# Attention and compressed scores as three one-pass products of rounded parts and remainders

## The chip, the cores and the metric

The kernel runs on one core of one Trainium2 chip. The time of a run is the device time of that core in microseconds (us). Beside timed runs there is one profiled execution of the kernel before; all rows below are from it. The engines are called as the profile calls them: PE is TensorE (matmuls; PEld is its loading of weights), DVE VectorE, ACT ScalarE, POOL GpSimd, SP SyncE.

## What is computed

The program is a decoder trunk of two layers on 256 tokens of width 1024, in fp32. Each layer is a feed-forward half step, a token mixer and another feed-forward half step. The mixer of the first layer is sparse attention (NSA) with three branches, that of the second is forgetting attention (FoX). Both have 16 heads of width 64; NSA has 4 key and value heads, each shared by four query heads. The scores that the change is about, cut from the reference:

```
# NSA: q 256x16x64, three kinds of keys for 4 key heads; 15 compressed keys from blocks of 32 tokens
s_c = einsum('bqgrd,bngd->bgrqn', qc, k_cmp) * scale + head_bias(bucket(dist_c))   # compressed
s_s = einsum('bqgrd,bgqld->bgrql', qc, k_g)  * scale + bias_s                      # selected blocks
s_w = einsum('bqgrd,blgd->bgrql',  qc, k_w)  * scale + head_bias(bucket(dist_w))   # window
p = masked_softmax(s, mask);  o = einsum(p, v);  out = sum of gate * o over the branches
# FoX: 16 key heads, cq and cT are running sums of log forget gates
s = einsum('bqhd,bkhd->bhqk', qc, k) * scale + cq[..., None] - cT[:, :, None, :]
```

With 256 tokens the selected blocks and the window both reach over all earlier tokens, so either branch is a causal score of 256 queries against 256 keys.

## The kernel before, in words

**Products of weights.** A weight unit is a tile of 128 x 2048 fp32 that a DMA brings into a ring. ACT casts it to a rounded type of fp32 (`whi`, line 927 or 914) and DVE subtracts this from the original (`wlo`, line 1320 or 1303). Activations are split in the same way (`thi`, `tlo`). `three()` in lines 401 to 405 then adds three one-pass products in one PSUM bank: rounded by rounded, and each remainder by the other side's rounded part. On PE a matmul's stationary operand ("weights") is loaded first, up to 128 columns; the other operand streams through.

**Scores.** A head pair is an *item*: its two heads stand on the two halves of the 128 partitions of `qT` (queries) and `kT` (keys). `scores` (lines 604 to 615) loads the queries of one token tile and streams the keys up to that tile's end: 256 columns for the later 128 tokens, 128 for the earlier. The operands are plain fp32, and such a native matmul shows as two records. NSA has 16 items (8 pairs by 2 branches, `nsa_keys`, `nsa_values`), FoX has 8. Each item goes through PE as `scores`, `turn_probs` (six transposes) and `values`; `items` writes this sequence out, with the scores two items ahead of the values. DVE takes the maxima (`add_max`, line 1460, its result in `nmx`, line 1463), ACT the exponentials (line 1051) and the copies of the turned probabilities.

**Queries and keys.** They are transposed in *rounds* into the banks `tb[0]` and `tb[1]` in turn (`round_`, lines 584 to 594: eight transposes a round, line 592). Query rounds 8 to 11 and 16 to 19 hold two pairs each. `q_half` copies a round in two parts, ACT the first 256 columns (line 1044) and DVE the second (line 1442), which waits for ACT's. Key rounds 4 to 7 and 12 to 15 are copied by partition halves: ACT's `lower` (line 1040) takes the lower 64, DVE's `upper` the others, each as soon as the round is there. A round may begin when both copies of the round two before it are done (semaphores `s_ra`, `s_rd`).

**Compressed scores.** `cmp_layer2` makes 15 compressed keys and values for each key head. DVE copies the keys to `kcb` (line 1610, a block-diagonal tile with the zeros written at the start by POOL), multiplies the values by block masks (line 1614) and sets `s_kcb`. `cmp_scores` (lines 798 to 807) waits for that and does 8 pairs by 2 token tiles, 30 columns of `kcb` each; ahead of pair 4 it waits for the copies of rounds 10 and 11.

**The order around it.** Every engine's program is written out by hand. On PE, NSA's attention begins with `scores(0)`, a weight unit, `turn_probs(0)`, `cmp_layer2`, `scores(1)`, `scores(2)`, `values(0)`, rounds 10 and 11, `cmp_scores`, then `items`. On DVE `cmp_keys_values` (from line 1605) stands between the maxima of items 1 and 2. In FoX the order is rounds 16 and 17, their copies awaited, `scores(16)`, `scores(17)`, a weight unit, `turn_probs(16)`, `scores(18)`, `values(16)`, rounds 18 and 19, then `items`, which awaits the last copies at its start.

Of the kernel before, what the change touches and what calls it, by code (L numbers as in the profile page):

```python
# [101 lines left out]
def yoco_trunk(nc, x, norm_g, ffn_w_in, ffn_w_out, nsa_w_in, nsa_cmp_pos, nsa_cmp_w1, nsa_cmp_w2,  # L102
               nsa_w_out, rel_bias, kv_norm_g, fox_w_kvf, fox_b_f, fox_w_q, fox_w_out, final_g, out):
    ctx = ExitStack()
    with ctx:
# [21 lines left out]
        qT = sb("qT", [P, H // 2, SEQ])  # L127
        nat = sb("nat", [P, 4096])
        kT = sb("kT", [P, 8, SEQ])
# [17 lines left out]
        kcb = sb("kcb", [P, G, 2, NCMP])  # L147
# [19 lines left out]
        kd = nat[:, 0:4096].rearrange("p (t k g u d) -> p t k g u d", t=NT, k=4, g=G, u=2)  # L167
# [26 lines left out]
        gwlo = glo[:, :, :].rearrange("p a n -> p (a n)")  # L194
        onat = xn[:, :, :].rearrange("p t (h d) -> p t h d", h=H)
# [192 lines left out]
        def _(pe):  # L388
# [207 lines left out]
            def kv_round(r, kind, g0):  # L596
                round_(r, [lambda t, g=g: kd[:, t, kind, g].rearrange("p u d -> p (u d)")
                           for g in (g0, g0 + 1)])
# [5 lines left out]
            def scores(n, kidx, p):  # L604
# [302 lines left out]
        def _(act):  # L907
# [197 lines left out]
            def kv_copy(bank, kind, a, used):  # L1105
                act.wait_ge(s_used, used)
                act.mul(kd[:, 0, kind], bank[:, 0:KVD].rearrange("p (g d) -> p g d", d=DH).unsqueeze(2)
# [55 lines left out]
            for r in range(2):  # L1163
                lower(4 + r, kT[0:DH, 2 * r:2 * r + 2, :])
# [3 lines left out]
            for r in range(2):  # L1168
                lower(6 + r, kT[0:DH, 4 + 2 * r:6 + 2 * r, :])
# [58 lines left out]
            for i in range(2):  # L1228
                lower(12 + i, kT[0:DH, 2 * i:2 * i + 2, :])
            hi(U_KV + 6)  # L1230
            for i in range(2, 4):
                lower(12 + i, kT[0:DH, 2 * i:2 * i + 2, :])
# [56 lines left out]
        def _(dve):  # L1289
# [144 lines left out]
            def upper(r, dst):  # L1434

                dve.wait_ge(s_rt, r + 1)
# [458 lines left out]
```

## Time and profile before

| what | value |
| --- | --- |
| three timed runs, median (lowest, highest) | 1065.62 us (1064.27, 1069.48) |
| the profiled execution's own time | 1069.5 us |
| its span in the trace | 1067.5 us |
| PE busy | 98% of the span |
| DVE, ACT, POOL busy | 56%, 49%, 7% |
| mean granted PE clock | 0.989 of full speed |

The span is the stretch from the first to the last record of the trace; the profiled execution's time is 2 us longer and stands at the upper end of the timed runs. The page names engine, line and operation as `out<-in`, by the tiles' names in the program. A row's duration of one matmul goes from its start to its modelled end. Matmuls overlap, so what one of a chain of them costs is the distance of two starts, or the time of a group divided by its count. The granted clock (PEclk) is given as a share of full speed; its two levels are 1.2 and 2.4 GHz.

### The profile page before, as it was taken

The page shows a single profiled execution, that of the slowest core. Times are in us where ns is not written, and L with a number is a line of the kernel's source. Part 1 is how long each engine was busy: PE and PEld are TensorE (multiplying, and loading weights), DVE is VectorE, ACT ScalarE, POOL GpSimd, SP SyncE. Part 2 cuts the span into 40 slices and gives each one's busy share as a digit, 9 for nine tenths or more (in the row PEclk, how much of TensorE's full clock was granted, in tenths as well). Part 3 has the DMA queues.
Part 4 walks back from the last instruction along what each step waited for, and adds up shares of the span by engine and source line. Part 5 has one row for each costly group of instructions (what it writes and reads, how often), then busy time and mean ns, then how long its engine had stood idle before and what let it go on. Part 6 is the DMA issues. An engine that isn't in the chain of part 4 may idle for free.

```text
span 1067.5 us, 14133 instructions
## 1 busy us (share of the span) xinstructions
PE 1048.2 (98%) x5147; PEld 871.8 (82%) x5147; DVE 598.7 (56%) x832; ACT 525.7 (49%) x691; POOL 73.4 (7%) x108
## 2 busy tenths in 40 slices
PE   8999999999999999999999999999998999999997
PEld 7888888888788888888888788888887888888886
DVE  5554454777475564455466775445565556555444
ACT  7444434756475554434455544443465646334444
POOL 0040000000012000000000390000000000000000
PEclk9999999999899999999999999999999999999999
DMA  7776757447301365555545665555544136555541
GB/s 239 236 199 217 213 188 243 158 159 237 118 2 41 109 206 190 185 176 196 193 150 170 236 198 196 196 168 188 195 158 158 41 104 214 189 183 196 196 157 40
DMA packets 128709, 182.45 MB, mean 171 GB/s; under 512 B 5960, under 2 KB 100272, under 8 KB 128544
## 3 DMA queue, kind: packets, MB, share of 16 engines
q1 hardware_dynamic: 127040, 176.18, 49.9%
q0 software_dynamic: 1456, 5.72, 2.3%
q8 instruction: 24, 0.39, 0.2%
q14 instruction: 13, 0.11, 0.0%
q10 hardware_dynamic: 176, 0.05, 0.0%
HBM read 180.34 MB, written 1.59 MB: 170 GB/s over the span
## 4 chain that ended last, share of the span: by engine, by line
PE 96%; DVE 2%; ACT 1%; issue 1%; DMA 0%; ACTq 0%; DVEq 0%
PE inb L403 15%; PE inb L405 15%; PE inb L404 15%; PE acc L403 13%; PE acc L405 13%; PE acc L404 13%; PE inb L640 2%; PE acc L613 2%; PE tb L512 2%; PE tb L625 2%; PE inb L637 1%; PE tb L592 1%; PE acc L397 0%; PE tb L397 0%; DMA rel_s<-in_rel_bias 0%
## 5 line engine op out<-in xcount | busy, mean ns | idle before, releaser
L1320 DVE TENSOR_TENSOR wlo<-raw,whi 128x2048 fp32r<-128x2048 f32 x108 | 250.1, 2316 | 233.4 <-ACT whi L927 233.4
L927 ACT CAST whi<-raw 128x2048 fp32r<-128x2048 f32 x108 | 206.5, 1912 | 216.0 <-PE acc L405 117.8
L403 PE MATMUL inb<-whi,thi 128*128 128x512 f32 x720 | 281.8, 391 | 0.0
L405 PE MATMUL inb<-whi,tlo 128*128 128x512 f32 x720 | 280.6, 390 | 0.0
L404 PE MATMUL inb<-wlo,thi 128*128 128x512 f32 x720 | 280.3, 389 | 0.0
L405 PEld LDWEIGHTS inb<-whi,tlo 128*128 128x128 f32 x720 | 135.2, 188 | 28.5
L404 PEld LDWEIGHTS inb<-wlo,thi 128*128 128x128 f32 x720 | 135.3, 188 | 27.8
L403 PEld LDWEIGHTS inb<-whi,thi 128*128 128x128 f32 x720 | 135.2, 188 | 27.7
L1303 DVE TENSOR_TENSOR wlo<-raw,whi 128x2048 fp32r<-128x2048 f32 x55 | 129.5, 2358 | 46.0 <-ACT whi L914 45.8
L403 PE MATMUL acc<-whi,ghi 128*128 128x512 f32 x320 | 128.6, 402 | 0.0
L405 PE MATMUL acc<-whi,glo 128*128 128x512 f32 x320 | 125.2, 391 | 0.0
L404 PE MATMUL acc<-wlo,ghi 128*128 128x512 f32 x320 | 124.7, 390 | 0.0
L914 ACT CAST whi<-raw 128x2048 fp32r<-128x2048 f32 x55 | 105.3, 1920 | 10.5 <-PE acc L405 9.5
L980 ACT ACTIVATE sa<-inb,rstd 128x256 f32<-128x256 f32 x80 | 34.0, 471 | 139.2 <-PE inb L405 139.2
L403 PE MATMUL acc<-whi,thi 128*128 128x512 f32 x224 | 91.3, 408 | 4.5 <-DVE tlo L1350 3.2
L405 PE MATMUL acc<-whi,tlo 128*128 128x512 f32 x224 | 89.2, 398 | 0.0
L404 PE MATMUL acc<-wlo,thi 128*128 128x512 f32 x224 | 89.1, 398 | 0.0
L405 PEld LDWEIGHTS acc<-whi,glo 128*128 128x128 f32 x320 | 60.1, 188 | 12.9
L1367 DVE SCALAR_TENSOR_TENSOR gg<-inb,rstd,sa 128x256 f32<-128x256 f32 x80 | 35.4, 480 | 62.7 <-ACT sa L980 62.7
L404 PEld LDWEIGHTS acc<-wlo,ghi 128*128 128x128 f32 x320 | 60.3, 188 | 11.0
L403 PEld LDWEIGHTS acc<-whi,ghi 128*128 128x128 f32 x320 | 60.2, 188 | 10.9
L403 PEld LDWEIGHTS acc<-whi,thi 128*128 128x128 f32 x224 | 43.1, 193 | 15.4 <-issue 4.3
(231 smaller groups left out, 989.4 us busy)
## 6 DMA issues: line engine op xcount, KB each, us to landing
raw<-in_ffn_w_in SPq DMA_DIRECT2D x174, 512.0 KB, 4.7
raw<-in_ffn_w_out SPq DMA_DIRECT2D x88, 512.0 KB, 4.0
raw<-in_nsa_w_in SPq DMA_DIRECT2D x20, 512.0 KB, 4.1
raw<-in_fox_w_kvf SPq DMA_DIRECT2D x16, 512.0 KB, 4.6
raw<-in_nsa_cmp_w SPq DMA_DIRECT2D x8, 512.0 KB, 4.4
raw<-in_nsa_w_out SPq DMA_DIRECT2D x8, 512.0 KB, 4.9
raw<-in_fox_w_q SPq DMA_DIRECT2D x8, 512.0 KB, 4.2
raw<-in_fox_w_out SPq DMA_DIRECT2D x8, 512.0 KB, 4.4
```

The costliest lines, as they stand in the source:

```text
L403: pe.matmul(o, lh, rh, start=start, stop=False, skip_group_check=True)
L404: pe.matmul(o, lh, rl, start=False, stop=False, skip_group_check=True)
L405: return pe.matmul(o, ll, rh, start=False, stop=stop, skip_group_check=True)
L512: mm = pe.transpose(tb[0][:, k * SEQ + t * P:k * SEQ + (t + 1) * P], gg[:, t, k * P:(k + 1) * P], ident[:, :])
L613: mm = pe.matmul(acc[2 * (n % 2) + h][:, c0:c0 + keys], qT[rows, p, t * P:(t + 1) * P], kT[rows, kidx, 0:keys], start=True, stop=True)
L625: mm = pe.transpose(tb[h][:, i * P:(i + 1) * P], probs[:, n % 2, c:c + P], ident[:, :])
L914: act.copy(whi[u % RING][:, :], raw[u % RING][:, :]).then_inc(s_hi, 1)
L927: act.copy(whi[u % RING][:, :], raw[u % RING][:, :]).then_inc(s_hi, 1)
L980: act.activation(sa[:, t, :], banks[t][:, 0:FC], ACT.Silu, scale=rstd[:, t:t + 1]).then_inc(s_silu, 1)
L1303: dve.tensor_tensor(wlo[u % RING][:, :], raw[u % RING][:, :], whi[u % RING][:, :].bitcast(F32), ALU.subtract).then_inc(s_lo, 1)
L1320: dve.tensor_tensor(wlo[u % RING][:, :], raw[u % RING][:, :], whi[u % RING][:, :].bitcast(F32), ALU.subtract).then_inc(s_lo, 1)
L1367: dve.scalar_tensor_tensor(out=gg[:, t, :], in0=banks[t][:, FC:2 * FC], scalar=rstd[:, t:t + 1], in1=sa[:, t, :], op0=ALU.mult, op1=ALU.mu ...
```

## The change

`qT`, `kT` and `kcb` become the rounded type and hold the rounded part. New tiles `k_lo` and `kcb_lo` hold the remainders of the keys. The remainders of the queries lie for pairs 0 to 3 in `ghi` and `glo`, and for pairs 4 to 7 in a new tile `q_lo`. `scores` does three products for each head and token tile, heads in turn, so twelve matmuls an item in place of four; `cmp_scores` calls `three()` and has 48 matmuls in place of 16. For a round ACT now casts all 512 columns on all partitions (`key_hi` for `lower`, and `q_half`), and DVE subtracts the cast from the bank, 512 columns, after it (`key_lo` for `upper`, and `q_half`). The compressed keys' two copies become copy, subtraction, copy, subtraction, each subtraction waiting for its copy (`step`). `nat`, the staging tile of the keys ahead of the rounds, is halved and holds two kinds of keys at a time. One memset on POOL is added.

```
-                    for h in range(2):
-                        rows = slice(h * DH, (h + 1) * DH)
-                        mm = pe.matmul(acc[2 * (n % 2) + h][:, c0:c0 + keys], qT[rows, p, t * P:(t + 1) * P],
-                                       kT[rows, kidx, 0:keys], start=True, stop=True)
+                    tok = slice(t * P, (t + 1) * P)
+                    for i, (q, k) in enumerate([(qT[:, p, :], kT), (qT[:, p, :], k_lo), (qlo[p], kT)]):
+                        for h in range(2):
+                            rows = slice(h * DH, (h + 1) * DH)
+                            mm = pe.matmul(acc[2 * (n % 2) + h][:, c0:c0 + keys], q[rows, tok],
+                                           k[rows, kidx, 0:keys], start=i == 0, stop=i == 2)
...
-                        mm = pe.matmul(inb[1][:, c0:c0 + 2 * NCMP], qT[:, p, t * P:(t + 1) * P],
-                                       kcb[:, p // 2].rearrange("p u n -> p (u n)"), start=True, stop=True)
+                        tok = slice(t * P, (t + 1) * P)
+                        k_hi, k_low = [k[:, p // 2].rearrange("p u n -> p (u n)") for k in (kcb, kcb_lo)]
+                        mm = three(inb[1][:, c0:c0 + 2 * NCMP], qT[:, p, tok], qlo[p][:, tok], k_hi, k_low,
+                                   True, True)
...
-            def lower(r, dst):
+            def key_hi(r, c):
                 act.wait_ge(s_rt, r + 1)
-                act.copy(dst, tb[r % 2][0:DH, :]).then_inc(s_ra, 1)
+                act.copy(kT[:, c:c + 2, :].rearrange("p k n -> p (k n)"), tb[r % 2][:, :]).then_inc(s_ra, 1)
             def q_half(r, i):
                 act.wait_ge(s_rt, r + 1)
-                act.copy(qT[:, 2 * i, :], tb[r % 2][:, 0:SEQ]).then_inc(s_ra, 1)
+                act.copy(qT[:, 2 * i:2 * i + 2, :].rearrange("p k n -> p (k n)"), tb[r % 2][:, :]).then_inc(s_ra, 1)
...
-            def upper(r, dst):
-                dve.wait_ge(s_rt, r + 1)
-                dve.tensor_copy(dst, tb[r % 2][DH:P, :]).then_inc(s_rd, 1)
+            def key_lo(r, c):
+                dve.wait_ge(s_ra, r + 1)
+                dve.tensor_tensor(k_lo[:, c:c + 2, :].rearrange("p k n -> p (k n)"), tb[r % 2][:, :],
+                                  kT[:, c:c + 2, :].rearrange("p k n -> p (k n)").bitcast(F32),
+                                  ALU.subtract).then_inc(s_rd, 1)
             def q_half(r, i):
-                dve.wait_ge(s_rt, r + 1)
                 dve.wait_ge(s_ra, r + 1)
-                dve.tensor_copy(qT[:, 2 * i + 1, :], tb[r % 2][:, SEQ:2 * SEQ]).then_inc(s_rd, 1)
+                dve.tensor_tensor(qlo2[i].rearrange("p k n -> p (k n)"), tb[r % 2][:, :],
+                                  qT[:, 2 * i:2 * i + 2, :].rearrange("p k n -> p (k n)").bitcast(F32),
+                                  ALU.subtract).then_inc(s_rd, 1)
...
                 for u in range(2):
-                    dve.tensor_copy(kcb[u * DH:(u + 1) * DH, :, u, :],
-                                    inb[1][u * DH:(u + 1) * DH, 0:GN].rearrange("p (g n) -> p g n", g=G))
+                    rows = slice(u * DH, (u + 1) * DH)
+                    step(dve.tensor_copy(kcb[rows, :, u, :], inb[1][rows, 0:GN].rearrange("p (g n) -> p g n", g=G)))
+                    dve.tensor_tensor(kcb_lo[rows, :, u, :], inb[1][rows, 0:GN].rearrange("p (g n) -> p g n", g=G),
+                                      kcb[rows, :, u, :].bitcast(F32), ALU.subtract)
...
-            pool.memset(kcb[:, :, :, :], 0.0).then_inc(s_const, 1)
+            pool.memset(kcb[:, :, :, :].bitcast(F32), 0.0)
+            pool.memset(kcb_lo[:, :, :, :].bitcast(F32), 0.0).then_inc(s_const, 1)
```

On PE, where the last query round, the compressed scores and the first scores of `items` follow each other, there stands before:

```order
L592 MATMUL tb<-ident,xn 128x128 x8
L805 MATMUL inb<-kcb,qT 128x30 x16
L613 MATMUL acc<-kT,qT 128x256 x2
L613 MATMUL acc<-kT,qT 128x128 x2
L625 MATMUL tb<-ident,work 128x128 x6
```

and now, from the last of the sixteen token tiles of the compressed scores on:

```order
L408 MATMUL inb<-kcb,qT 128x30
L409 MATMUL inb<-kcb_lo,qT 128x30
L410 MATMUL inb<-kcb,q_lo 128x30
L620 MATMUL acc<-kT,qT 128x256 x2
L620 MATMUL acc<-k_lo,qT 128x256 x2
L620 MATMUL acc<-kT,glo 128x256 x2
L620 MATMUL acc<-kT,qT 128x128 x2
L620 MATMUL acc<-k_lo,qT 128x128 x2
L620 MATMUL acc<-kT,glo 128x128 x2
L632 MATMUL tb<-ident,work 128x128 x6
```

Each matmul of before has become three in its own place; the steps around them keep their order.

On DVE, the compressed keys between the maxima of items 1 and 2 (lines 1460 and 1463, `low` is the tile of the masked values), before:

```order
L1463 TENSOR_SCALAR nmx<-mx 128x4
L1610 COPY kcb<-inb 64x4x15 x2
L1614 TENSOR_TENSOR low<-inb,blkmask 120x512 x2
L1460 ISA work,mx<-acc,bias 128x256
L1460 ISA mx 128x1
```

and now:

```order
L1475 TENSOR_SCALAR nmx<-mx 128x4
L1623 CAST kcb<-inb 64x4x15
L1624 TENSOR_TENSOR kcb_lo<-inb,kcb 64x4x15
L1623 CAST kcb<-inb 64x4x15
L1624 TENSOR_TENSOR kcb_lo<-inb,kcb 64x4x15
L1628 TENSOR_TENSOR low<-inb,blkmask 120x512 x2
L1472 ISA work,mx<-acc,bias 128x256
L1472 ISA mx 128x1
```

Two subtractions stand between the copies now, ahead of the masked values and of item 2's maxima.

## Rows read from the trace of the kernel before

**Rows 1.** Page: busy us (share) xinstructions by engine; the chain's shares by engine.

```profile
PE 1048.2 (98%) x5147; PEld 871.8 (82%) x5147; DVE 598.7 (56%) x832; ACT 525.7 (49%) x691; POOL 73.4 (7%) x108
...
PE 96%; DVE 2%; ACT 1%; issue 1%; DMA 0%; ACTq 0%; DVEq 0%
```

**Rows 2.** Chain in order of time (start us, us, what), 318 to 325, NSA items.

```profile
319.59 0.91 PE inb L824 x2
320.50 0.85 PE acc L613 x8
...
322.33 0.45 PE inb L640 x4
...
323.45 0.85 PE acc L613 x8
```

**Rows 3.** Timeline, PE: start us, us, engine line op out<-in; one-pass products.

```profile
238.37 0.39 PE L404 MATMUL inb<-wlo,thi 128*128 128x512 f32 x1
238.60 0.39 PE L405 MATMUL inb<-whi,tlo 128*128 128x512 f32 x1
238.82 0.28 PE L403 MATMUL acc<-whi,fhi 128*60 128x256 f32 x1
238.94 0.28 PE L404 MATMUL acc<-wlo,fhi 128*60 128x256 f32 x1
```

**Rows 4.** Lines by form and line 613's instructions, PEld: busy, mean ns; min/median/max.

```profile
L404 PEld LDWEIGHTS acc<-wlo,fhi 128*128 128x128 f32 x32 | 6.0, 188 | 1.4
L404 PEld LDWEIGHTS acc<-wlo,fhi 128*60 128x60 f32 x32 | 4.2, 132 | 0.1
...
L404 PEld LDWEIGHTS acc<-tlo,ghi 128*16 128x16 f32 x8 | 0.8, 94 | 0.1
...
L613 PEld LDWEIGHTS acc<-kT,qT x192: 182/187/335, 268.8 to 839.7; 64*128 64x128 f32 x192
```

**Rows 5.** Timeline, PE, 281 to 290: compressed scores, in brackets idle before and releaser.

```profile
281.39 1.97 PE L805 MATMUL inb<-kcb,qT 128*128 128x30 f32 x16 [0.15 <-DVE low L1614]
285.43 2.84 PE L805 MATMUL inb<-kcb,qT 128*128 128x30 f32 x16 [2.06 <-DVE qT L1442]
288.20 1.65 PE L613 MATMUL acc<-kT,qT 64*128 64x256 f32 x8
```

**Rows 6.** Timeline, DVE and ACT, 279.5 to 285.3: compressed keys and last query copies.

```profile
279.58 0.45 DVE L1610 COPY kcb<-inb 64x60 f32<-64x60 f32 x2
280.05 1.29 DVE L1614 TENSOR_TENSOR low<-inb,blkmask 120x512 f32<-120x512 f32 x2
...
284.08 0.62 ACT L1044 COPY qT<-tb 128x256 f32<-128x256 f32 x2
284.53 0.75 DVE L1442 COPY qT<-tb 128x256 f32<-128x256 f32 x2 [1.14 <-ACT qT L1044]
```

**Rows 7.** Lines by form, ACT and DVE: busy us, mean ns, idle before.

```profile
L1040 ACT COPY kT<-tb 64x512 f32<-64x512 f32 x8 | 4.2, 579 | 3.7 <-PE tb L592 3.6
...
L1350 DVE TENSOR_TENSOR tlo<-inb,thi 128x512 fp32r<-128x512 f32 x8 | 5.5, 686 | 6.6 <-ACT thi L965 6.5
```

**Rows 8.** Windows: us, busy (x) of PE PEld DVE ACT POOL, PEclk, DMA, GB/s.

```profile
281.00:286.20 5.20, 2.98 (x27) 2.67 (x25) 3.04 (x15) 2.21 (x7) 0.00 (x0) 1.00 0.01 2
286.20:293.10 6.90, 6.90 (x35) 5.71 (x35) 1.71 (x10) 1.26 (x3) 0.00 (x0) 0.51 0.01 2
300.00:334.00 34.00, 33.94 (x275) 28.48 (x274) 27.73 (x133) 25.37 (x66) 9.35 (x9) 1.00 0.01 1
822.10:829.00 6.90, 6.90 (x37) 5.93 (x33) 2.82 (x13) 2.23 (x6) 0.00 (x0) 0.51 0.47 150
```

**Rows 9.** Timeline, PE, FoX: the first scores, and those behind the weight unit.

```profile
811.40 1.58 PE L613 MATMUL acc<-kT,qT 64*128 64x256 f32 x16 [0.60 <-ACT qT L1044]
...
821.71 1.27 PE L613 MATMUL acc<-kT,qT 64*128 64x256 f32 x8 [2.40 <-issue]
```

**Rows 10.** Chain in order of time, FoX, 823 to 830: values, then scores.

```profile
824.88 0.85 PE inb L640 x4
...
827.44 1.58 PE acc L613 x8
```

More of the change, by code:

```diff
@@ L126, in yoco_trunk @@
         gg = sb("gg", [P, NT, FC])
-        qT = sb("qT", [P, H // 2, SEQ])
-        nat = sb("nat", [P, 4096])
-        kT = sb("kT", [P, 8, SEQ])
+        qT = sb("qT", [P, H // 2, SEQ], F32R)
+        q_lo = sb("q_lo", [P, H // 4, SEQ], F32R)
+        nat = sb("nat", [P, 2048])
+        kT = sb("kT", [P, 8, SEQ], F32R)
+        k_lo = sb("k_lo", [P, 8, SEQ], F32R)
         vx = sb("vx", [P, NT * H // 2 * VP])
@@ L146, in yoco_trunk @@
         blkmask = sb("blkmask", [HN, 8])
-        kcb = sb("kcb", [P, G, 2, NCMP])
+        kcb = sb("kcb", [P, G, 2, NCMP], F32R)
+        kcb_lo = sb("kcb_lo", [P, G, 2, NCMP], F32R)
         epst = sb("epst", [P, 1])
@@ L165, in yoco_trunk @@
         rel_s = sb("rel_s", [NB, H])
-        kd = nat[:, 0:4096].rearrange("p (t k g u d) -> p t k g u d", t=NT, k=4, g=G, u=2)
+        kd = nat[:, :].rearrange("p (t k g u d) -> p t k g u d", t=NT, k=2, g=G, u=2)
         vd = vx[:, 0:NT * 4 * VP].rearrange("p (t a i n) -> p t a i n", t=NT, a=2, i=2)
@@ L194, in yoco_trunk @@
         gwlo = glo[:, :, :].rearrange("p a n -> p (a n)")
+        qlo = [ghi[:, 0, :], ghi[:, 1, :], glo[:, 0, :], glo[:, 1, :]] + [q_lo[:, p, :] for p in range(H // 4)]
+        qlo2 = [ghi[:, :, :], glo[:, :, :], q_lo[:, 0:2, :], q_lo[:, 2:4, :]]
         onat = xn[:, :, :].rearrange("p t (h d) -> p t h d", h=H)
@@ L596, in kv_round @@
             def kv_round(r, kind, g0):
-                round_(r, [lambda t, g=g: kd[:, t, kind, g].rearrange("p u d -> p (u d)")
+                round_(r, [lambda t, g=g: kd[:, t, kind % 2, g].rearrange("p u d -> p (u d)")
                            for g in (g0, g0 + 1)])
@@ L1106, in kv_copy @@
                 act.wait_ge(s_used, used)
-                act.mul(kd[:, 0, kind], bank[:, 0:KVD].rearrange("p (g d) -> p g d", d=DH).unsqueeze(2)
+                act.mul(kd[:, 0, kind % 2], bank[:, 0:KVD].rearrange("p (g d) -> p g d", d=DH).unsqueeze(2)
                         .broadcast_to([P, G, 2, DH]), rstd[:, 0:1])
@@ L1163, in _ @@
             for r in range(2):
-                lower(4 + r, kT[0:DH, 2 * r:2 * r + 2, :])
+                key_hi(4 + r, 2 * r)
             hi(U_NSA + 7)
@@ L1168, in _ @@
             for r in range(2):
-                lower(6 + r, kT[0:DH, 4 + 2 * r:6 + 2 * r, :])
+                key_hi(6 + r, 4 + 2 * r)
             hi(U_NSA + 9)
@@ L1228, in _ @@
             for i in range(2):
-                lower(12 + i, kT[0:DH, 2 * i:2 * i + 2, :])
+                key_hi(12 + i, 2 * i)
             hi(U_KV + 6)
             for i in range(2, 4):
-                lower(12 + i, kT[0:DH, 2 * i:2 * i + 2, :])
+                key_hi(12 + i, 2 * i)
             hi(U_KV + 7)
@@ L1534, in kv_copy @@
                 dve.wait_ge(s_used, used)
-                dve.tensor_scalar(kd[:, 1, kind], bank[:, 0:KVD].rearrange("p (g d) -> p g d", d=DH)
+                dve.tensor_scalar(kd[:, 1, kind % 2], bank[:, 0:KVD].rearrange("p (g d) -> p g d", d=DH)
                                   .unsqueeze(2).broadcast_to([P, G, 2, DH]), rstd[:, 1:2], None, ALU.mult)
@@ L1586, in _ @@
             for r in range(2):
-                upper(4 + r, kT[DH:P, 2 * r:2 * r + 2, :])
+                key_lo(4 + r, 2 * r)
             windows(1)
@@ L1592, in _ @@
             for r in range(2):
-                upper(6 + r, kT[DH:P, 4 + 2 * r:6 + 2 * r, :])
+                key_lo(6 + r, 4 + 2 * r)
             lo(U_NSA + 9)
@@ L1706, in _ @@
             for i in range(2):
-                upper(12 + i, kT[DH:P, 2 * i:2 * i + 2, :])
+                key_lo(12 + i, 2 * i)
             step(dve.tensor_scalar(fcor, fcor, -1.0, None, ALU.add))
@@ L1718, in _ @@
             for i in range(2, 4):
-                upper(12 + i, kT[DH:P, 2 * i:2 * i + 2, :])
+                key_lo(12 + i, 2 * i)
             lo(U_KV + 7)
```

## The prediction, made before the changed kernel ran

> **What bounds the kernel now.** The page's engine line and its chain come first [rows 1]: PE is busy 98% of the span and makes up 96% of the chain, DVE 2%, ACT 1%. So a microsecond counts only where PE's queue grows, shrinks or stands still. Next come the two attention parts, in the chain by time, in PE's timeline and in windows with the granted clock. Over 34 us of NSA items PE is busy 33.94 us [rows 8], and the chain goes from values to scores without leaving PE [rows 2]: there a shorter score step pays in full. PE stands still in three places near the change: 2.06 us before the second half of the compressed scores, waiting for DVE's query copies [rows 5], and 0.60 us and 2.40 us in FoX [rows 9]. Behind two of these holes the granted clock is 0.51, the lower level of 1.2 GHz, from 286.2 to 293.1 and from 822.1 to 829.0 [rows 8]. At that level four value records take 0.85 us instead of 0.45 us [rows 2, 10].
>
> **Attention scores (24 items).** Removed: four native fp32 matmuls an item, eight records, 0.85 us [rows 2]. Added: twelve one-pass matmuls. What may limit them is the stream of key columns or the load of the query weights.
>
> The stream: two native records of 512 columns take 0.91 us [rows 2], 0.89 ns a column; a one-pass 512-column product takes 0.23 us [rows 3], 0.45 ns. Before, one head streams 2 x (256 + 128) = 768 columns x 0.89 = 0.68 us. Both heads in turn would take 1.37 us, so the 0.85 us shows them side by side, with 0.17 us for first load and drain. After, a head streams 3 x 384 = 1152 columns x 0.45 = 0.52 us; with the 0.17 us that is 0.69 us, 0.16 us less.
>
> The load: every record loads its own weights. Load records last 94, 132 and 188 ns for 16, 60 and 128 columns [rows 4], 0.84 ns a column, so 128 columns cost about 107 ns whatever is streamed. Values stream 65 columns (0.06 us by the rate above), yet come every 0.45/4 = 0.11 us [rows 2]; sixteen records of 30 columns took 1.97 us, some 0.12 us each [rows 5]. A load thus hides only behind a product that is as long. A one-pass product of 256 columns comes every 0.12 us [rows 3]; one of 128 columns would be shorter than its load. Six pairs: 3 x 0.12 + 3 x 0.11 = 0.69 us, plus 0.17 us, less 0.05 us because the last product streams half as long: 0.81 us.
>
> I take a gain of 0.02 us an item, between 0.16 us (stream alone) and a loss of 0.06 us (0.12 us for each pair and nothing gained at the end), because the value rows are the nearest to a short product with a full load. Over 24 items: 0.5 us gained, bounds 3.8 us gained and 1.5 us lost.
>
> A rule speaks for more. The Trainium skill ("FP8 and Floating Point Precision", TensorE Precision Notes) says that true FP32 takes four passes; three instead would save a quarter of the stream, 24 x 0.17 = 4.1 us, where the load-limited sum gives 0.5 us. Two records at 0.89 ns a column agree with four passes at 0.45 ns, so the trace bears out the count; the load is what it leaves out. Another rule speaks against the change: the Trainium skill ("TensorE: Matmul & The Clock Gate", Part 3, The mechanism) says that loads overlap running matmuls only in another row group. Then each product would stand behind its own load, and an item would grow to 3 x (0.11 + 0.12) + 3 x (0.11 + 0.06) + 0.17 = 1.37 us, 12 us more over 24. By the same rule the native item would take 2 x (0.11 + 0.23) + 2 x (0.11 + 0.11) + 0.17 = 1.29 us; it takes 0.85 us, so the trace refutes it here.
>
> **Compressed scores.** Sixteen native matmuls (32 records of 30 columns) become 48 one-pass ones, all load-limited. Three things come on top of each other.
> - DVE makes the compressed keys with two copies, 0.45 us together [rows 6]. With two subtractions between them, each waiting for its copy, I take twice that, 0.5 us more (0.4 to 0.7 us). Behind them on DVE stand the values' block masks, on which PE starts, and the maxima of item 2, on which ACT's exponentials and then its query copies wait: 0.5 us later all of it.
> - The last query rounds. Before: ACT copies 256 columns twice (from 284.08, 0.62 us), DVE twice (until 285.28) [rows 6]. After: ACT rounds 512 columns twice, 0.58 us each [rows 7], and DVE subtracts 512 columns twice, 0.69 us each [rows 7], the first only behind the first rounding: 284.08 + 0.58 + 0.04 + 2 x 0.65 = 286.0. That is 0.7 us more (0.5 to 0.9 us) on PE's wait.
> - The first 24 records (2.7 us) lie beside this wait: 16 took 1.97 us of a stretch that lasts from 281.4 to 285.4. The second 24 do not. At the full clock they take 2.7 us against 1.8 us, at the lower one 24 x 0.21 = 5.1 us against the 2.84 us seen [rows 5]; the clock fell 0.8 us after the earlier sixteen began.
>
> So the second half begins at 285.43 + 1.2 = 286.6, by then at the lower clock, and ends at 291.7 instead of 288.3: 3.4 us later. What the items then do at the lower clock was 4.8 us before (288.3 to 293.1). If it rises as long after the scores begin again, the 3.4 us stay; if at the same moment, 1.4 us at half pace are left instead of 4.8 us, and 1.7 us come back. I take 3.4 us, since with the added records PE has only streamed 30 columns at a time for longer before. Bounds: 1.7 us, and 5.1 us if the low stretch is 3.4 us longer.
>
> **FoX queries.** Rounds 16 and 17 get the same casts and subtractions. PE waits only for round 16, but for DVE's part: 0.6 us of idle time becomes 0.58 + 0.04 + 0.69 us of copying in place of about 0.9 us, 0.4 us more (0 to 0.6 us). It passes on: these scores, the maxima, ACT's exponentials, the next weight unit and DVE's query chunk all follow, and end the 2.40 us wait [rows 9]. Rounds 18 and 19 are covered by the 1.58 us of scores at 827.44 [rows 10]: the second cast and its subtraction end at about 828.8, the scores at 829.0. Without this cover they cost about 0.3 us.
>
> **At no cost.** Eight key rounds: ACT's copies had 512 columns already, 0.58 us [rows 7]; DVE's become subtractions of 0.69 us that wait for ACT's cast, 0.6 us later. The matmul units between these rounds and PE's first use hide it; without them it would be 0.6 us twice. One more memset on POOL lies at the start, where PE doesn't wait for that count. The smaller staging tile writes its second pair of kinds where the first was turned long before, and no wait is added.
>
> **The sum.** -0.5 + 3.4 + 0.4 = +3.3 us. The profiled execution took 1069.5 us (span 1067.5 us), so the same execution would take 1072.8 us. It is as long as the longest of the three timed runs and 3.9 us over their median of 1065.62 us. On the median I put the same difference: **1068.9 us**. About 0.5% (5.3 us) is what a measurement of this kernel can tell from no change, so this counts as the same.
>
> **Rivals.**
> - *Stream-limited scores.* If one-pass loads hide better than the native ones seen, the items gain 3.8 us to 4.1 us, and the compressed scores cost their lower bound: 1065.6 - 4.0 + 1.7 + 0.4 = 1063.7 us; with loads at half price the compressed part costs nothing and it is about 1060 us. Against: a 128-column load lasts 188 ns in one-pass products and 187 ns (median) in native ones [rows 4].
> - *Slow narrow products* (the other side). No row shows a one-pass product under 256 columns. Nearest upper price: both records of a native matmul, 2 x 0.89 ns x 128 = 0.23 us instead of 0.11 us, three pairs an item: +0.35 us, 24 items: +8.3 us, 1077.2 us. It decides from about 0.15 us a product on.
> - *A longer low clock.* Scores and compressed records stream fewer columns in the same time than before. If the clock stays at the lower level over more items, each further 3.4 us cost 1.7 us; two to three such stretches in NSA and one in FoX give +5 to +7 us: about 1075 us. For it: it stayed low 6.9 us twice [rows 8]. Against: at 0.51 the items themselves brought it back both times.
> - *Heads in turn.* If accumulating products of two heads do not run side by side, an item takes 12 x 0.11 + 0.17 = 1.5 us: +16 us, 1085 us. Against: they did in native form.
>
> **How the numbers follow.** Forecast 0.49, own range 1066 to 1071 us. Stream-limited 0.14, of it 0.06 faster by over 0.5%. Longer low clock 0.17, of it 0.14 slower. Slow narrow products 0.17 and heads in turn 0.03, both slower. A twentieth of all lies in the forecast's slow end. So faster 0.06, slower 0.14 + 0.17 + 0.03 + 0.05 = 0.39, within 0.5% the 0.55 that are left. The range must reach the two middle rivals: 1063 to 1079 us; beyond it are the turn-taking heads, the half-price loads and the worst of the narrow products and the clock.
>
> **What would show it.** In the changed profile: twelve score records an item in 0.78 to 0.88 us; a pitch near 0.11 us for the 128-column and 30-column products; PE's wait before the second compressed half ending near 286.6; that half taking about 5 us at the lower clock, and the clock coming back between 293 and 297; PE's first FoX wait near 1.0 us. Wrong if the narrow products come every 0.06 us or every 0.2 us, if the low stretches differ in number or length from before by more than one, or if the two heads' records no longer start together.

## The result, and the profile after

With the prediction on record, the changed kernel ran four times: 1070.59, 1070.78, 1084.94 and 1085.48 us. The median, 1077.86 us, lies between two groups, where no execution is; the kernel before took 1065.71 us (four runs, 1064.27 to 1069.48). The ratio on record is 1.0105, with a 95% interval of 1.0075 to 1.0135. Twelve more executions of the same kernel (experiment 1) gave nine from 1067.30 to 1071.44 us and three from 1083.30 to 1084.66 us. Of all sixteen, eleven are short, with a mean of 1069.7 us, and five are long, at 1083.3 to 1085.5 us; none of the 82 executions of the kernel before is over 1069.51 us. The ratios of the later runs leave out some of the long executions, those more than 1.5% above a kernel's fastest, and keep others, so means of the short group and counts of the long one stand beside the ratios.

The profiled execution is a short one: 1070.59 us, span 1068.5 us, 1.0 us longer than the span of before. The page's engine line and its chain by engine answer to [rows 1]:

```profile
PE 1050.9 (98%) x5259; PEld 877.3 (82%) x5259; DVE 598.4 (56%) x834; ACT 527.7 (49%) x691; POOL 73.5 (7%) x109
PE 97%; DVE 1%; ACT 1%; issue 0%; DMA 0%; ACTq 0%; DVEq 0%
```

PE bounds as before. In the chain by time (start us, us, what) the twelve score records of an item take what the eight took in [rows 2]:

```profile
320.07 0.84 PE acc L620 x12
...
321.88 0.45 PE inb L647 x4
...
323.91 0.84 PE acc L620 x12
```

In PE's timeline (start us, us, engine line op out<-in) one such group reads, from its second pair on:

```profile
298.87 0.29 PE L620 MATMUL acc<-k_lo,qT 64*128 64x256 f32 x2
298.99 0.29 PE L620 MATMUL acc<-kT,q_lo 64*128 64x256 f32 x2
299.11 0.23 PE L620 MATMUL acc<-kT,qT 64*128 64x128 f32 x2
299.17 0.28 PE L620 MATMUL acc<-k_lo,qT 64*128 64x128 f32 x2
299.28 0.28 PE L620 MATMUL acc<-kT,q_lo 64*128 64x128 f32 x2
299.49 0.77 PE L632 MATMUL tb<-ident,work 128*128 128x128 f32 x5
```

Each row is a pair, one matmul of either head. The pairs of 256 columns come 0.12 us apart, the pitch of a single product of 256 columns in [rows 3], so the two heads run side by side. The first pair of 128 columns is followed after 0.06 us, the second after 0.11 us; the three and the end take from 299.11 to 299.49. The loads show why the short pairs gain little. In another item they come 0.11 us apart for 256 and for 128 columns alike (PEld's timeline, 320.00 to 320.56):

```profile
320.23 0.19 PEld L620 LDWEIGHTS acc<-kT,glo 64*128 64x128 f32 x2
320.34 0.19 PEld L620 LDWEIGHTS acc<-kT,qT 64*128 64x128 f32 x2
320.45 0.20 PEld L620 LDWEIGHTS acc<-k_lo,qT 64*128 64x128 f32 x2
```

The compressed scores, PE's timeline with idle time and its releaser in brackets, answer to [rows 5]:

```profile
281.87 0.28 PE L408 MATMUL inb<-kcb,qT 128*128 128x30 f32 x1 [0.62 <-DVE low L1628]
...
282.56 0.26 PE L408 MATMUL inb<-kcb,qT 128*128 128x30 f32 x1
...
285.09 0.37 PE L408 MATMUL inb<-kcb,qT 128*128 128x30 f32 x1
...
286.59 0.37 PE L408 MATMUL inb<-kcb,qT 128*128 128x30 f32 x1 [0.70 <-DVE q_lo L1452]
...
291.06 0.37 PE L408 MATMUL inb<-kcb,qT 128*128 128x30 f32 x1
...
291.79 0.58 PE L620 MATMUL acc<-kT,qT 64*128 64x256 f32 x2
```

Line 408 begins every third product: 0.69 us for six, 0.115 us each, at the full clock (281.87 to 282.56), and 4.47 us for 21, 0.21 us each, at the lower one (286.59 to 291.06). The first half begins at 281.87 (281.39 before), the second at 286.59 (285.43), and item 3's scores follow at 291.79 (288.20). What PE waits for stands in the timelines of DVE and ACT, as in [rows 6]. DVE:

```profile
279.56 0.21 DVE L1623 CAST kcb<-inb 64x60 fp32r<-64x60 f32 x1
...
280.52 1.29 DVE L1628 TENSOR_TENSOR low<-inb,blkmask 120x512 f32<-120x512 f32 x2
...
285.15 1.29 DVE L1452 TENSOR_TENSOR q_lo<-tb,qT 128x512 fp32r<-128x512 f32 x2 [1.29 <-ACT qT L1053]
```

And ACT:

```profile
284.56 1.04 ACT L1053 CAST qT<-tb 128x512 fp32r<-128x512 f32 x2
```

The windows (us, busy time and count of PE, PEld, DVE, ACT, POOL, then the granted clock, DMA share, GB/s), as in [rows 8]:

```profile
283.30:297.00 13.70, 13.00 (x71) 12.32 (x71) 3.91 (x15) 3.98 (x11) 0.00 (x0) 0.50 0.00 1
300.00:334.00 34.00, 33.87 (x315) 29.10 (x314) 27.60 (x133) 25.59 (x67) 8.35 (x7) 1.00 0.01 2
826.00:832.90 6.90, 6.90 (x40) 6.10 (x41) 3.56 (x14) 3.75 (x9) 0.00 (x0) 0.51 0.34 115
```

The lower level, 1.2 GHz, now lasts from 283.3 to 297.0, 13.7 us, where it lasted 6.9 us; in FoX one such stretch of 6.9 us is there as before. The first scores of FoX and those behind the weight unit, as in [rows 9]:

```profile
814.20 0.39 PE L620 MATMUL acc<-kT,qT 64*128 64x256 f32 x2 [1.01 <-ACT qT L1053]
...
824.49 0.39 PE L620 MATMUL acc<-kT,qT 64*128 64x256 f32 x2 [2.36 <-issue]
```

### The profile page after: what moved, and what is told of

Read it like the earlier page. It is cut to its first block, busy times and chain, and to the rows that moved or that the text cites. A ratio compares the mean times of both kernels' runs of the same rounds, so it can differ in the third digit from the quotient of the medians.

```text
span 1068.5 us, 14352 instructions
## 1 busy us (share of the span) xinstructions
PE 1050.9 (98%) x5259; PEld 877.3 (82%) x5259; DVE 598.4 (56%) x834; ACT 527.7 (49%) x691; POOL 73.5 (7%) x109
## 4 chain that ended last, share of the span: by engine, by line
PE 97%; DVE 1%; ACT 1%; issue 0%; DMA 0%; ACTq 0%; DVEq 0%
PE inb L408 16%; PE inb L410 15%; PE inb L409 15%; PE acc L408 13%; PE acc L410 13%; PE acc L409 13%; PE acc L620 2%; PE inb L647 2%; PE tb L632 2%; PE tb L517 2%; PE inb L644 1%; PE tb L597 1%; PE acc L402 1%; PE tb L402 0%; DMA rel_s<-in_rel_bias 0%
```

## The experiments

Two questions were open: where the steady 3 us come from, and what sets an execution on the long path. Theory A puts the long executions down to the lower clock, which the one-pass items don't end; its rivals are in the expectations. Every ratio is against the kernel before, run on the same chip.

**1. The changed kernel again** (no edit).

> The changed kernel once more, to see how its times spread. Four executions took 1070.6, 1070.8, 1085.0 and 1085.5 us, with mean granted clocks of 0.987, 0.988, 0.973 and 0.974. Theory A (clock): the times fall into groups again, and in each execution the time lost against the shortest one is half of the extra time spent at the lower level, so about 14.5 us more for 0.0135 less mean clock; in a long execution the lower clock lasts through more of the attention items. Theory B (work): the change costs some 3 to 4 us by what PE waits for and does at either clock, and the long executions are chance; then the before kernel on the same chip should now and then show such a time too.

Measured: nine executions from 1067.30 to 1071.44 us, mean 1069.43 us, and three at 1083.30, 1083.96 and 1084.66 us; before 1066.51 us in the mean (35 executions, 1063.69 to 1069.51). Ratio 1.0038 [1.0013, 1.0064]. The profiled execution is a long one, 1083.96 us with a mean clock of 0.973. Its windows:

```profile
283.80:324.80 41.00, 39.44 (x211) 36.08 (x212) 17.60 (x80) 16.07 (x40) 0.68 (x1) 0.50 0.00 1
325.00:345.00 20.00, 20.00 (x184) 17.07 (x183) 15.99 (x76) 14.68 (x37) 7.47 (x7) 1.00 0.01 2
```

Its chain in order of time, inside the first of them:

```profile
304.37 1.48 PE acc L620 x12
305.85 1.47 PE tb L632 x6
...
310.63 1.48 PE acc L620 x12
```

The clock falls at 283.8 us and stays at the lower level for 41.0 us, through most of the NSA items. That is 0.5 us later than in the short execution, and another place in the program: there it falls within the first half of the compressed products, here 0.3 us behind it, while PE waits for the query remainders. PE's timeline:

```profile
283.22 0.26 PE L410 MATMUL inb<-kcb,glo 128*128 128x30 f32 x1
285.36 0.36 PE L408 MATMUL inb<-kcb,qT 128*128 128x30 f32 x1 [1.87 <-DVE q_lo L1452]
```

PE is busy for 39.44 us of the 41.0 us: behind this wait it does not stand idle, it streams at half pace, and an item's scores take 1.48 us instead of 0.84 us. Against the short execution that is 27.3 us more at the lower level, half of which is 13.7 us; the two times differ by 13.4 us (1083.96 and 1070.59 us). Two smaller differences nearly cancel: the long execution reached the compressed scores 1.2 us earlier (280.63 against 281.87) and has one more low stretch of 3.4 us late in FoX, from 860.6 us. So the clock accounts for this long execution to about a microsecond, and the other four have mean granted clocks like it (0.973 to 0.977, the short ones 0.986 to 0.992). Theory B falls: it cannot be chance, since the kernel before never shows it.

**2. One-pass attention scores, native compressed scores.** The tile `kcb` is plain fp32 again.

```
-                        mm = three(inb[1][:, c0:c0 + 2 * NCMP], qT[:, p, tok], qlo[p][:, tok], k_hi, k_low,
-                                   True, True)
+                        mm = pe.matmul(inb[1][:, c0:c0 + 2 * NCMP], qT[:, p, tok].bitcast(F32),
+                                       kcb[:, p // 2].rearrange("p u n -> p (u n)"), start=True, stop=True)
...
-                    step(dve.tensor_copy(kcb[rows, :, u, :], inb[1][rows, 0:GN].rearrange("p (g n) -> p g n", g=G)))
-                    dve.tensor_tensor(kcb_lo[rows, :, u, :], inb[1][rows, 0:GN].rearrange("p (g n) -> p g n", g=G),
-                                      kcb[rows, :, u, :].bitcast(F32), ALU.subtract)
+                    dve.tensor_copy(kcb[rows, :, u, :], inb[1][rows, 0:GN].rearrange("p (g n) -> p g n", g=G))
```

> The attention scores stay three one-pass products; the compressed scores are 16 native matmuls again, of the rounded queries and fp32 keys, and the two subtractions of the compressed keys are gone. Left out: the query remainders' part of the compressed scores. Theory A: what keeps the clock low for long is the items with one-pass scores, so executions over 1078 us occur here as well, and the short ones lie near 1067 us (0.7 us for the query rounds, 0.4 us in FoX, less 0.5 us in the scores). Theory A': it is the 48 narrow compressed products that make the fall long, and then every execution lies near 1067 us. Theory B: near 1067 us.

Measured: ten executions from 1066.53 to 1069.40 us, mean 1067.34 us, 0.8 us over before (1066.51), and two at 1080.75 and 1082.32 us. Ratio 1.002 [0.9995, 1.0045]. The profiled one is a long one (1080.75 us), with this window:

```profile
285.00:322.50 37.50, 37.11 (x200) 33.84 (x200) 16.56 (x79) 15.47 (x38) 0.02 (x1) 0.50 0.00 1
```

Without the 48 narrow products the long executions are still there; A', as put, falls. And without them the steady loss is 0.8 us instead of 2.9 us: some 2.1 us of it are these products, with the two subtractions on DVE that go with them.

**3. Native attention scores, one-pass compressed scores.**

```
-                    for i, (q, k) in enumerate([(qT[:, p, :], kT), (qT[:, p, :], k_lo), (qlo[p], kT)]):
-                        for h in range(2):
...
+                    for h in range(2):
+                        rows = slice(h * DH, (h + 1) * DH)
+                        mm = pe.matmul(acc[2 * (n % 2) + h][:, c0:c0 + keys], qT[rows, p, tok].bitcast(F32),
+                                       kT[rows, kidx, 0:keys].bitcast(F32), start=True, stop=True)
```

> The compressed scores stay 48 one-pass products; the attention scores are native fp32 matmuls again, four an item, on the rounded queries and keys. Left out: the remainders' part of the attention scores. The rounds and their subtractions stay. Theory A: the native scores bring the clock back after two or three stretches of 3.4 us, so no execution is over 1075 us; all lie at 1068 to 1071 us. Theory A' (narrow compressed products): two groups again, the upper over 1078 us. Theory B: 1069 to 1070 us, one group.

Measured: twelve executions from 1067.64 to 1072.73 us, mean 1069.51 us, none long; 3.0 us over before, ratio 1.0027 [1.0017, 1.0037]. The window of the profiled one:

```profile
282.10:295.80 13.70, 12.62 (x60) 11.38 (x61) 3.84 (x14) 3.87 (x11) 0.00 (x0) 0.50 0.01 2
```

The steady loss of 3 us stands without the one-pass attention scores, so these have no visible part in it. Beside experiment 2 it splits into some 2.1 us for the compressed products and 0.8 us for what both kernels keep, the rounds' casts and subtractions in NSA and FoX. The clock of the profiled execution stays low as long as in the short one of the changed kernel; that the native items bring it back each time is told by the times and by the mean granted clocks, 0.988 to 0.992 in all twelve.

**4. The last query rounds copied earlier.**

On ACT, then on DVE:

```
-            exps(2)
             q_half(10, 2)
             q_half(11, 3)
+            exps(2)
...
-            output(0, 0, 1, True)
             q_half(10, 2)
             q_half(11, 3)
+            output(0, 0, 1, True)
```

> The changed kernel with one step moved: ACT rounds query rounds 10 and 11 ahead of item 2's exponentials, and DVE subtracts them ahead of the output of item 0, so that PE's wait before the second half of the compressed scores (0.7 us idle at 286.6 in the profile of after) goes, and the second half begins about 2 us earlier. If the wait makes the clock fall, it does not fall near 283 us and the time is 1064 to 1066 us in all executions. If the narrow products themselves make it fall, the clock falls at about the same place, the second half takes 5 us all the same, and the gain is 1 to 2 us in the short executions, with long executions as before.

Measured: ten executions from 1065.29 to 1070.03 us, mean 1067.04 us, and two at 1081.79 and 1082.45 us; ratio 1.0003 [0.9991, 1.0016]. In the window behind the fall:

```profile
283.20:296.80 13.60, 13.60 (x74) 12.99 (x74) 4.39 (x16) 3.67 (x10) 0.00 (x0) 0.50 0.00 1
```

PE is busy throughout, the wait before the second half is gone, and the short executions gain 2.4 us. The clock falls at 283.2 us all the same, within the first half, so that wait does not cause it. A wait of 0.62 us ahead of the first half (281.26 to 281.88) is still there; whether the clock falls without any wait is left to experiment 11. Two executions are long without the wait, too.

**5. Native scores in items 3 to 6 only.**

```
+                    if 3 <= n <= 6:
+                        for h in range(2):
+                            rows = slice(h * DH, (h + 1) * DH)
+                            mm = pe.matmul(acc[2 * (n % 2) + h][:, c0:c0 + keys], qT[rows, p, tok].bitcast(F32),
+                                           kT[rows, kidx, 0:keys].bitcast(F32), start=True, stop=True)
+                        continue
```

> The changed kernel, but items 3 to 6, the four that follow the compressed scores, have native fp32 scores of the rounded queries and keys; the other 20 items keep three products. Left out: the remainders' part of those four items. At the full clock an item costs the same either way (0.84 us and 0.85 us). Theory A (one-pass items at the lower clock don't bring it back): native items bring it back as in the kernel with native scores throughout, so the low stretch that begins near 283 us lasts 10 to 14 us in every execution, none is over 1075 us, and the median is 1069 to 1070 us. Rival: what counts is something else that the native scores change later on; then about one execution in five is over 1080 us, as in the changed kernel (3 of 12).

Measured: seven executions from 1069.09 to 1072.67 us, mean 1070.64 us against 1067.11 us of before on that chip; ratio 1.0038 [1.0023, 1.0053], none long. The low stretch of the profiled one:

```profile
282.60:296.20 13.60, 12.05 (x58) 10.81 (x57) 4.12 (x14) 3.77 (x10) 0.00 (x0) 0.50 0.00 0
```

It points to theory A: four native items behind the fall, and no long execution. Seven executions without one would come about in one case of fourteen if the rate were 5 in 16 (11/16 to the seventh power is 0.07), so alone it isn't proof; experiment 3 with twelve (0.01) says the same. Counted together, 9 of 40 executions are long where the items behind the fall are one-pass ones of the form of the change (the changed kernel and experiments 2 and 4), and none of 19 where they are native. A split as uneven would come about by chance in some 2 cases of 100.

**6. The narrow attention products widened.**

```
-                    keys = (t + 1) * P
+                    keys = SEQ
```

> The changed kernel, with the products of the earlier token tile over 256 key columns in place of 128; the 128 columns more go to a part of the bank that nothing reads. If the 128-column products are limited by the load of their weights, an item's scores grow from 0.84 us to 0.87-0.90 us, 0.7 to 1.4 us over 24 items; if they are limited by their stream, they grow by 3 x 128 x 0.45 ns = 0.17 us, 4.1 us over 24 items. On the clock, theory A: an item streams 50% more score columns at nearly no more time, so the items bring the clock back sooner and executions over 1078 us get rarer or vanish; the rival (streaming doesn't matter, time does) expects about one execution in five over 1080 us as before.

Measured: nine executions from 1069.24 to 1072.74 us, mean 1070.88 us, 3.8 us over before on that chip; ratio 1.0034 [1.0022, 1.0047], none long. One item in the chain by time, then the low window:

```profile
301.46 0.91 PE acc L620 x12
```

```profile
284.90:295.20 10.30, 9.18 (x50) 8.62 (x52) 1.79 (x7) 1.09 (x3) 0.00 (x0) 0.50 0.00 0
```

An item grows by 0.07 us where the stream would have made it 0.17 us: a 128-column product costs nearly as much as a 256-column one, and the load carries most of it. The low stretch ends after 10.3 us instead of 13.7 us. It began, at 284.9 us, in the same wait as that of the long execution of experiment 1:

```profile
286.02 0.37 PE L408 MATMUL inb<-kcb,qT 128*128 128x30 f32 x1 [1.87 <-DVE q_lo L1452]
```

From the same place the wide items brought the clock back where the narrower ones had not for 41.0 us. That no execution is long speaks for theory A with the same reserve as in experiment 5.

**7. The compressed scores spread.**

On PE:

```
-            pair_round(10, xn, 2)
-            pair_round(11, xn, 3)
-            cmp_scores()
+            cmp_scores(0)
+            cmp_scores(1)
+            pair_round(10, xn, 2)
+            cmp_scores(2)
+            pair_round(11, xn, 3)
+            cmp_scores(3)
             items(0, nsa_keys, nsa_values, 16,
-                  {15: lambda: project_first(U_NSA_OUT, 0)},
-                  {4: cmp_turn, 6: lambda: cmp_values(0), 7: lambda: cmp_values(1),
+                  {1: lambda: rounds_copied(12), 2: lambda: cmp_scores(5), 3: lambda: cmp_scores(7), 5: cmp_turn,
+                   15: lambda: project_first(U_NSA_OUT, 0)},
+                  {1: lambda: cmp_scores(4), 2: lambda: cmp_scores(6), 6: lambda: cmp_values(0), 7: lambda: cmp_values(1),
```

`cmp_scores(p)` does one pair. On DVE `cmp_keys_values` goes ahead of the maxima of item 1 and `cmp_shift` one item back, on ACT `cmp_exp` one item back. To this comes the edit of experiment 4.

> The changed kernel with the compressed scores taken apart: the eight pairs no longer follow each other, but stand one or two at a time between the last query rounds and between steps of items 1 to 3; DVE makes the compressed keys ahead of the maxima of item 1, and the last query rounds are copied ahead of item 2's exponentials and item 0's output. No step is added or left out. If the clock falls because PE streams little for several us at a time, it does not fall near 283 us at all: the 10.5 us from the last round to the first scores of item 3 shrink to the 5.1 us of 48 products, and the 2.6 us lost behind it go: 1061 to 1064 us in every execution. If it falls all the same, 1066 to 1069 us with long executions as before.

Measured: from 1062.90 to 1083.91 us in twelve executions, median 1077.33 us, nine of them over 1072 us; ratio 1.0033 [1.0, 1.0067]. The profiled one (1072.43 us):

```profile
282.90:306.80 23.90, 23.90 (x135) 23.20 (x133) 12.02 (x49) 10.94 (x27) 0.00 (x0) 0.50 0.00 1
```

Both expectations missed. By the times the clock mostly fell all the same, and in the profiled execution it stayed low longer than in the short ones of the changed kernel: the narrow products now stand among the items that would have to bring it back. Only the fastest execution is where the order was meant to put all.

**8. The same order with native products throughout**, made of the kernel before.

> The kernel before (native scores, 16 native compressed products) with the same order as the spread one. If the fall of the clock is avoided, the 7.0 us from the last round to the first scores of item 3 become about 3.9 us (32 records at 0.12 us) and the 2.4 us lost behind it go: 1060 to 1063 us, about 1 us less than the spread one-pass kernel, since it has 16 records fewer and the scores cost the same. If the clock falls all the same: 1064 to 1066 us.

Measured: six executions from 1059.39 to 1062.69 us, median 1061.54 us, ratio 0.9949 [0.9932, 0.9965]. The window over the place of the fall:

```profile
279.00:300.00 21.00, 19.95 (x177) 18.23 (x176) 16.36 (x82) 15.38 (x42) 0.00 (x0) 1.00 0.01 2
```

The clock holds. This kernel is 5 to 6 us faster than the kernel before, and faster than the changed one.

**9. The spread order, one-pass attention scores, native compressed scores** (the edits of experiments 7 and 2).

> The spread order with one-pass attention scores, but with 16 native compressed products of the rounded queries and fp32 keys, as in the kernel before. Left out: the query remainders' part of the compressed scores. The spread order held the clock with native products throughout (1059.4 to 1062.7 us) and mostly lost it with one-pass products throughout (1062.9 to 1083.9 us). If the 48 narrow products are what PE streams too little in, the clock holds here near 283 us and the time is 1059 to 1063 us in every execution. If the one-pass attention scores are enough to lose it, some executions are over 1070 us.

Measured: six executions from 1061.00 to 1063.64 us, median 1061.55 us, ratio 0.9951 [0.9934, 0.9968]. In the same window:

```profile
279.00:300.00 21.00, 19.70 (x198) 18.49 (x198) 16.54 (x79) 15.94 (x42) 0.00 (x0) 1.00 0.01 2
```

At the full clock, one-pass attention scores cost what native ones cost, as far as the intervals tell (0.9951 beside 0.9949). Between experiments 7 and 9 only the compressed products differ, with the two subtractions on DVE: the 48 narrow ones are what loses the clock in the spread order.

**10. The spread order, all one-pass, with wide attention products** (the edits of experiments 7 and 6).

> The spread order, all products one-pass, with the attention products of the earlier token tile over 256 key columns as in the wide kernel. If the lower clock falls on the narrow compressed products, it still falls near 283 us in most executions, but the wide items bring it back sooner: 1063 to 1073 us, none over 1076 us. If the wide items between them are enough to hold it, 1063 to 1065 us in all.

Measured: seven executions from 1062.22 to 1065.05 us and four from 1074.68 to 1076.62 us; median 1064.91 us, before 1067.45 us; ratio 1.0014 [0.998, 1.0049]. In the profiled one, of the first group, the clock holds:

```profile
279.00:300.00 21.00, 20.10 (x195) 18.79 (x194) 16.22 (x80) 14.03 (x37) 0.00 (x0) 1.00 0.01 2
```

By their times, four of eleven lost the clock here, and nine of twelve in experiment 7: wide items between the narrow products hold it more often, and not always. Neither expectation came true: the clock fell neither in most executions nor in none, and the upper bound of 1076 us was missed by 0.6 us.

**11. The kernel before, with the edit of experiment 4 alone.**

> The kernel before, with the last query rounds copied ahead of item 2's exponentials and item 0's output, and nothing spread. PE's wait of 2.06 us goes. If the wait makes the clock fall, the low stretch behind it goes as well: 1061 to 1063 us, as in the spread kernel of native products. If the sixteen native products in a row make it fall, 1063 to 1065.5 us with a low stretch near 285 us, and the rest of the spread kernel's gain is the spreading.

Measured: eleven executions from 1060.09 to 1065.59 us, median 1063.21 us against 1067.45 us of before on that chip; ratio 0.9967 [0.9952, 0.9982]. PE's timeline, then two windows:

```profile
281.32 4.00 PE L805 MATMUL inb<-kcb,qT 128*128 128x30 f32 x32 [0.15 <-DVE low L1614]
```

```profile
286.20:289.60 3.40, 3.40 (x16) 2.67 (x17) 1.91 (x10) 1.47 (x4) 0.00 (x0) 0.50 0.00 0
279.00:286.20 7.20, 6.95 (x61) 6.43 (x61) 4.82 (x23) 3.51 (x10) 0.00 (x0) 1.00 0.16 53
```

The 32 records run through in 4.00 us, the wait is gone, and the low stretch is 3.4 us instead of 6.9 us. The two together are worth 2.06 + 1.75 = 3.8 us; the gain in the mean is 3.9 us. In the profiled execution the clock falls without that wait, behind the sixteen products in a row, for a shorter time. In experiment 8, which differs from this one by the spreading and the steps moved for it, it held; the spreading is worth some 2 us more.

## Why the prediction was right, and where it was not

The time lies in the range. By the first four executions the change is slower by over 0.5%, which had a chance of 0.39, and not within 0.5% (0.55); the mean of all sixteen, 1074.3 us, is 0.7% over before. The short executions are where the forecast had put the time, and of the median's 12 us the sum explains only their 3 us. That the median lies in the range is luck: two of the four executions were long, and with three of them it would have been near 1084 us, beyond the range.

**The steps of the sum held.** Attention scores: 0.83 us an item was worked out (0.85 less 0.02), 0.84 us measured, so some 0.2 us gained in place of 0.5 us, and experiment 9 beside 8 shows nothing gained. The load as the limit held too: experiment 6 added 128 columns to half the products for 0.07 us an item, where the stream would ask 0.17 us. The rule of the Trainium skill that a load overlaps only a matmul in another row group ("TensorE: Matmul & The Clock Gate", Part 3, The mechanism) would have given 1.37 us for an item; the trace of after refutes it a second time, with 0.84 us.

Compressed scores: DVE's block of copies begins at 279.56 and the masks at 280.52, 0.49 us more than before (0.5 us expected). The two rounds on ACT and DVE end at 286.44, 285.15 + 1.29 (286.0 + 0.5 = 286.5 expected), PE's second half begins at 286.59 (286.6) and gives way to the scores at 291.79 (291.7). The items then stayed at the lower clock for 5.2 us, until 297.0 (4.8 us assumed, so the cost stays). A sign of being wrong did come: this low stretch is 6.8 us longer than before, two of the prediction's steps of 3.4 us. Its first 3.3 us cost nothing, because it began within the first half (at 283.3 us, against 286.2 us in the kernel before) and the second half had to wait for its queries anyway, until 286.59. The key rounds cost nothing, as put: none of the waits that the profile after lists for PE is for them. FoX: the wait of 0.60 us became 1.01 us (about 1.0 us). Experiment 3 puts the steady loss of the compressed scores at 3.0 us, with the rounds in it (3.4 + 0.4 expected), and the mean of the short executions, 1069.7 us, lies 0.8 us above the forecast. In the profiled pair the 3.6 us by which item 3 is late are down to 1.0 us at the end: the execution of before waited 0.73 us for a weight unit at 609 us, which that of after did not, and had one stretch more at the lower clock late in FoX. From before, a row of PE's timeline and a window:

```profile
609.23 0.47 PE L403 MATMUL acc<-whi,thi 128*128 128x512 f32 x1 [0.73 <-DVE wlo L1303]
...
846.00:849.50 3.50, 3.44 (x8) 2.80 (x9) 0.00 (x0) 0.00 (x0) 0.00 (x0) 0.51 0.60 205
```

**The step that failed is the size of the low clock.** It stood as a rival, "a longer low clock", with a cause that experiments 3, 5 and 6 speak for: one-pass items and narrow products stream fewer columns in the same time. But it was priced as two or three more low stretches in NSA and one in FoX, 5 to 7 us, with the remark that items at 0.51 had brought the clock back both times. That was seen with native items alone. One-pass items need not: in 5 of 16 executions they stayed at the lower level for most of NSA (41.0 us in the profiled one, by their times and mean clocks about as long in the others), which costs some 15 us between the means of the two groups. And it is no second forecast beside the first, to be weighed by a chance; the same program goes either way from one execution to the next. Since a median of four can fall between two such groups, 1077.86 us is a number that none of the sixteen executions took.

What the change gives away is shown by experiments 2, 3 and 9: three one-pass products in place of a native one gain nothing over an attention item, the narrow compressed ones cost some 2 us and the rounds and FoX another 0.8 us, and in a long execution the clock costs some 15 us more. Why an execution takes the long path and the next one doesn't is not settled. What the traces show is that the low stretch begins at a different point of the program: in the profiled long executions (experiments 1 and 2) while PE waited for the query remainders, until 285.36 and 285.39 us, in the profiled short ones (the first and experiment 4) within the first half of the compressed products. That is no rule: two executions of experiment 4, which has no such wait, are long. The runs did not move that point by itself, so the cause stays open.

**The other rivals.** Stream-limited scores fell with the 0.84 us. Slow narrow products fell: 30 columns come every 0.115 us at the full clock, and three pairs of 128 columns take less than 0.38 us, at most 0.13 us a pair against the 0.23 us of that rival. The 0.06 us that was named as a sign of being wrong is there behind the first of these pairs alone; over an item the loads set the pace. Heads in turn fell: a pair takes no longer than one product.

## What to carry to other kernels

Splitting a native matmul into three one-pass products gained nothing here over items of 256 and 128 columns, whose pace is that of the weight loads, and lost at 30 columns; count loads, not passes, and leave narrow products native. At 512 columns three products would take 3 x 0.23 = 0.69 us against 0.91 us for the native one, an estimate from [rows 2, 3] that no run tested. Where a stage streams little, price what lies behind it at both clocks, and ask whether that work has brought the clock back before or only work that streamed more. Moving a wait away and spreading the native narrow products among denser work was worth 4 to 6 us here.

## What the runs showed of the hardware that was not expected

- PE can be busy and stay at the lower level: 39.44 us of 41.00 us in the windows of experiment 1, at 0.50. The clock also fell with PE busy for 6.95 us of the 7.20 us ahead of it (experiment 11). The Trainium skill ("TensorE: Matmul & The Clock Gate", Part 1, What's actually happening) lists an idle stretch for the fall and sustained activity for the return; both rows differ from that, so a standstill was not what decided here. In the first row PE ran the second half of the narrow products and then one-pass items, in the second values, a round of transposes, the 32 narrow records and one item's native scores.
- The same kernel has two groups of times, 14.8 us apart in their means, on one core, while a kernel that differs by four items (experiment 5) shows only the lower group in seven executions.
- At the lower level the one-pass scores of an item take 1.48 us, 1.8 times the 0.84 us at the full one.
